# A fused DeltaNet / pooling / conv-MLP block on eight cores: the MLP's first tile reordered (gate normed ahead of h2, h2 in three operations, two high parts of w_down made in the last chain)

## The chip, the cores and the metric

The kernel runs as one program on the 8 cores of one Trainium2 chip. Each core computes 128 of the 1024 output tokens, and no core waits for another one. The metric is the device time in microseconds of the slowest core. In the texts, PE is TensorE, DVE is VectorE, ACT is ScalarE, POOL is GpSimd and SP is SyncE.

## The reference

Per layer (there is one), with D = 1024 and D_FF = 2816 = 22 x 128:

```python
h = rmsnorm(x, norm1_w)
proj = h @ w_in
o_a = gated_deltanet(...)                 # 4 heads, chunked delta rule
o_b = multiscale_pool(proj[..., c_a:], ...)
x = x + concatenate([o_a, o_b], -1) @ w_out
h = rmsnorm(x, norm2_w)
up = causal_dwconv(h @ w_up, ffn_conv_w) + ffn_conv_b   # width 3
gate, val = split(up, 2, axis=-1)
x = x + (silu(gate) * val) @ w_down
return rmsnorm(x, final_norm_w)
```

The change lies wholly between the last head's recurrence and the second of the 22 tiles of the MLP.

## The kernel before, in words

Every engine has its own instruction list, written out by hand, and runs it in order; the engines meet only at semaphores. A wait at the head of an engine's list holds back all that stands behind it. No planner places anything.

**Last chain.** After four passes over the heads, the chain of the last head (3) is left: 15 small steps in which PE and DVE take turns (`chain`, lines 1249 to 1269 for DVE, 1623 to 1638 for PE). PE fills its waits with the products of `cat` and `w_out` (line 1668). ACT runs `norm_o(0)` (lines 897 to 906) for heads 0 to 2 as the chain begins, then `evacuate_o(HEADS - 1)` (line 778), which copies the last head's output out of PSUM once the chain's last product is there, then `norm_o(1)` for that head: a square (L899), a sum over partitions on PE (`norm_sums(1)`, L1658), Ln (L903), Exp (L906). DVE multiplies `o_all` by the result (L1344) and by the gate `z_all` (L1348) into `cat`; both inputs of L1344 lie in SBUF. Only then can PE do its last eight products of `w_out`, behind its remaining filler.

**Residual and second norm.** For three groups of rows DVE adds the residual (L1353) into `x2` and makes `x2_w`, which is `x2` times `norm2_w`, row tile by row tile (L1358). PE forms the gate half of tile 0 of the up-projection from `x2_w`, unnormed (L1828), then the sum of squares (L1834), a transpose of `x2` (L1838), and the value half of tile 0 (L1864, e = 1). ACT makes `rstd2` (L923, L925), loads the table of Silu (L926), and copies the transposed residual to `res` (L928, 128x1024). DVE zeroes `rstd2` where no token is (L1362), makes `h2` from `x2`, `norm2_w` and `rstd2` in eight operations of 128x130 (L1365), and only then multiplies both halves of tile 0 by `rstd2` into `up_first` (L1371).

**The MLP's tiles.** For each of the 22 tiles g (128 hidden features) PE does the up-projection (L1864, two halves of 8 products each) and then the down-projection of the tile before, `down(g - 1)`: 6 products of 128x512 (L1418 to L1420), with high and low parts of both operands. A tile's elementwise work is `tap0` on ACT (L949, one for each half), two taps on DVE for each half (L1383), Silu on ACT (L953), the product of gate and value on DVE (L1388), the high part on ACT (L957) and the low part on DVE (L1391). For tile 0 `tap0` and the taps read `up_first` in SBUF; for every other tile they read PSUM. The high part of the tile's slice of `w_down` is a copy on ACT, `make_down_hi(g)` (L938, 128x1024), its low part a subtraction on POOL (L656) from SBUF to SBUF. POOL has nothing to do from the last head's preparation until the first of them.

**Weights.** SP issues `ring_up(g)` (L455, 1 MB) and `ring_down(g)` (L458, 512 KB) into a ring of five slots. The first five pairs are issued right behind the late part of `w_out`, at the start of the last chain; `w_up` of tile g + 5 waits for both up-projections of tile g, `w_down` of tile g + 5 for the low part of tile g.

The order on ACT before the change, around the first tile:

```python
norm_o(0)
evacuate_o(HEADS - 1)
...
act.preload_act_table(ACT.Silu)
act.wait_ge(S["resT_mm"], 1)
act.activation(res[:, :], bank(4, 2), ACT.Copy)
make_down_hi(0)
for g in range(FT): ...     # tap0 twice, Silu, act_hi, make_down_hi(g + 1)
```

Of the kernel before, what the change touches and what calls it, by code (L numbers as in the profile page):

```python
# [23 lines left out]
ALU = mybir.AluOpType  # L24
ACT = mybir.ActivationFunctionType

CORES = 8
P = 128
# [6 lines left out]
FFN_CONV = 3  # L35
LEAD = FFN_CONV - 1
WIN = P + LEAD
# [10 lines left out]
RING = 5  # L48
# [3 lines left out]
COL_NORM1, COL_NORM2, COL_CONV, COL_FFN_W = 0, 8, 16, 64  # L52
FT = 22
COL_FFN_B = COL_FFN_W + 2 * FT * FFN_CONV
# [14 lines left out]
NG = len(GROUPS)  # L69
# [65 lines left out]
def block_program(nc, xT, w_in, w_ba, cols_in, a_log, dt_bias, pos, pool_w, w_out, w_up, w_down,  # L135
# [3 lines left out]
    KT = D // P  # L139
# [9 lines left out]
    with ExitStack() as ctx:  # L149
        def sb(name, shape, dt=F32):  # L150
            return ctx.enter_context(nc.sbuf_tensor(name, shape, dt))

        def sem(name):
            return ctx.enter_context(nc.semaphore(name))
# [9 lines left out]
        def ring_up(g):  # L164
            at = (g % RING) * SLOT
            return ring[:, at:at + 2 * D].rearrange("p (e k n) -> p e k n", e=2, k=KT)

        def ring_down(g):
            at = (g % RING) * SLOT + 2 * D
            return ring[:, at:at + D]  # L170
# [29 lines left out]
        beta_m = sb("beta_m", [P, SEQ])  # L200
# [35 lines left out]
        cols = sb("cols", [P, COLS])  # L236
# [50 lines left out]
        x2 = x_win  # L287
        sq2 = cat
        h2 = kv[:, :, :].rearrange("p j t -> p (j t)")[:, 0:KT * WIN].rearrange("p (k t) -> p k t", k=KT)
        rstd2 = rstd_row[:, 0:WIN]  # L290
        down_hi, down_lo = slab_hi, slab_lo
        act_hi = rwin_hi[:, :].rearrange("p (s t) -> p s t", s=2)
        act_lo = rwin_lo[:, :].rearrange("p (s t) -> p s t", s=2)
        up_c = raw[:, 0, 0:6 * P].rearrange("p (s e t) -> p s e t", s=3, e=2)
# [5 lines left out]
        x2_w = [beta_m[:, k * WIN:(k + 1) * WIN] for k in range(KT - 1)] + [t1[:, 0:WIN]]  # L300
        up_first = raw[:, 1, 3 * P:3 * P + 2 * WIN].rearrange("p (e t) -> p e t", e=2)
# [5 lines left out]
        def bank(b, n=1):  # L307
            return ps[:, b * BANK:(b + n) * BANK]
# [4 lines left out]
        down_in = [sem(f"down_in{s}") for s in range(RING)]  # L313
# [13 lines left out]
        S = {n: sem(n) for n in names}  # L327
# [333 lines left out]
        def _(act):  # L661
# [114 lines left out]
            def evacuate_o(h):  # L776
                act.wait_ge(S["o_mm"], h + 1)
                act.activation(o_all[:, h, :], bank(6)[:, 2 * P:2 * P + WIN], ACT.Copy).then_inc(S["o_evac"], 1)
# [48 lines left out]
            for step in PREP:  # L827
# [4 lines left out]
                elif step == "kk":  # L832
                    act.wait_ge(S["cum_mm"], 1)
                    act.activation(ex[:, :, :, :].rearrange("p a h b -> p (a h b)"), bank(6)[:, 0:3 * HEADS * TT],
                                   ACT.Exp).then_inc(S["ex_done"], 1)
            for h in range(HEADS):
                for s, (step, _) in enumerate(STEPS):
                    slabs_to(splits_wanted(h, s))
                    if step.startswith("level"):
# [37 lines left out]
                    elif step == "vT_odd":  # L877
# [5 lines left out]
                        for n in range(TT // 2):  # L883
                            b = 2 * n + 1
                            last = act.activation(v_tok[h % 2][:, blk(b)], bank(5)[:, blk(n)], ACT.Copy,
                                                  scale=k_root[:, h, 0, b:b + 1])
# [8 lines left out]
            def norm_o(n):  # L895

                heads = NORM_HEADS[n]
                flat = o_sq[:, heads, :].rearrange("p h t -> p (h t)")
                act.activation(o_sq[:, heads, :], o_all[:, heads, :], ACT.Square).then_inc(S["osq_done"], 1)  # L899
                if n == 0:  # L900
                    act.preload_act_table_set(LN_EXP_SET)
                act.wait_ge(S["osum_mm"], n + 1)
                act.activation(flat, bank(NORM_BANK)[:, 0:(heads.stop - heads.start) * WIN], ACT.Ln,  # L903
                               scale=1.0 / P, bias=eps_b[:, :]).then_inc(S["oln"], 1)
                act.wait_ge(S["oln"], n + 1)
                act.activation(o_sq[:, heads, :], o_sq[:, heads, :], ACT.Exp, scale=-0.5).then_inc(S["o_r"], 1)  # L906

            act.wait_ge(S["o_evac"], HEADS - 1)

            act.wait_ge(S["l_done"], 3 * HEADS)  # L910
            norm_o(0)
            evacuate_o(HEADS - 1)
            act.wait_ge(S["o_evac"], HEADS)
            norm_o(1)
# [9 lines left out]
            act.wait_ge(S["ln2"], 1)  # L924
            act.activation(rstd2[:, :], rstd2[:, :], ACT.Exp, scale=-0.5).then_inc(S["rstd2_done"], 1)  # L925
            act.preload_act_table(ACT.Silu)  # L926
            act.wait_ge(S["resT_mm"], 1)
            act.activation(res[:, :], bank(4, 2), ACT.Copy).then_inc(S["res_done"], 1)  # L928

            def make_down_hi(g):  # L930
                act.wait_ge(down_in[g % RING], 16 * (g // RING + 1))
                if g >= 2:

                    act.wait_ge(S["down_mm"], g - 1)
                else:

                    act.wait_ge(S["dense_done"], NG)
                act.activation(down_hi[:, g % 2, :], ring_down(g), ACT.Copy).then_inc(S["down_hi_done"], 1)  # L938


            make_down_hi(0)
            for g in range(FT):
                for e in range(2):
                    up = bank(up_bank(g, e)) if g else up_first[:, e, :]
                    act.wait_ge(*((S["up_mm"], 2 * g + e + 1) if g else (S["normed2"], e + 2)))
                    if g >= 3:
                        act.wait_ge(S["act_done"], g - 2)
                    c = COL_FFN_W + (e * FT + g) * FFN_CONV
                    act.activation(up_c[:, g % 3, e, :], up[:, LEAD:WIN], ACT.Identity,  # L949
                                   scale=cols[:, c + 2:c + 3], bias=cols[:, COL_FFN_B + e * FT + g:][:, 0:1])\  # L950
                        .then_inc(S["tap0"], 1)
                act.wait_ge(S["tap_step"], 4 * g + 2)
                act.activation(up_c[:, g % 3, 0, :], up_c[:, g % 3, 0, :], ACT.Silu).then_inc(S["gate_silu"], 1)  # L953
                act.wait_ge(S["act_done"], g + 1)
                if g >= 2:
                    act.wait_ge(S["down_mm"], g - 1)
                act.activation(act_hi[:, g % 2, :], act_t[:, g % 3, :], ACT.Copy).then_inc(S["act_hi_done"], 1)  # L957
                if g + 1 < FT:
                    make_down_hi(g + 1)
            act.preload_act_table_set(LN_EXP_SET)  # L960
            for n in range(2):
# [10 lines left out]
        def _(dve):  # L972
# [302 lines left out]
            held = ""  # L1275
            for h in range(HEADS):
                for s, (step, _) in enumerate(STEPS):
                    evacuate_to(groups_done(h, s))
                    if step == "vT_even":
# [81 lines left out]

            dve.tensor_tensor(rstd2[:, 0:LEAD], rstd2[:, 0:LEAD], live[:, :], ALU.mult).then_inc(S["normed2"], 1)  # L1362
            dve.wait_ge(S["normed2"], 1)
            for k in range(KT):
                dve.scalar_tensor_tensor(h2[:, k, :], x2[:, k, :], cols[:, COL_NORM2 + k:COL_NORM2 + k + 1], rstd2[:, :],  # L1365
                                         ALU.mult, ALU.mult).then_inc(S["h2_done"], 1)


            for e in range(2):
                dve.wait_ge(S["up_mm"], e + 1)  # L1370
                dve.tensor_tensor(up_first[:, e, :], bank(up_bank(0, e))[:, 0:WIN], rstd2[:, :], ALU.mult)\  # L1371
                   .then_inc(S["normed2"], 1)
            for g in range(FT):
                for e in range(2):
                    c = COL_FFN_W + (e * FT + g) * FFN_CONV
                    y = up_c[:, g % 3, e, :]
                    up = bank(up_bank(g, e)) if g else up_first[:, e, :]
# [17 lines left out]
            for n in range(2):  # L1395
                c = slice(n * BANK, (n + 1) * BANK)
# [5 lines left out]
            for n in range(2):  # L1402
                c = slice(n * BANK, (n + 1) * BANK)
# [5 lines left out]
        def _(pe):  # L1409
# [432 lines left out]
            def down(g):  # L1842
                pe.wait_ge(S["down_lo_done"], g + 1)
                pe.wait_ge(S["act_lo_done"], g + 1)
                if g == 0:
                    pe.wait_ge(S["res_done"], 1)
                for n in range(2):
                    c = slice(n * BANK, (n + 1) * BANK)
                    last = split_product(bank(4 + n), act_hi[:, g % 2, :], act_lo[:, g % 2, :], down_hi[:, g % 2, c],
                                         down_lo[:, g % 2, c], g == 0, g == FT - 1)  # L1850
                last.then_inc(S["down_mm"], 1)
# [3 lines left out]
            for g in range(FT):  # L1855
                pe.wait_ge(up_in[g % RING], 16 * (g // RING + 1))
                for e in range(2) if g else (1,):
                    if g >= 2:

                        pe.wait_ge(S["tap_step"], 4 * (g - 2) + 2 * e + 2)  # L1860
                    for k in range(KT):
                        if g == 1 and e == 0:
                            pe.wait_ge(S["h2_done"], KT + k + 1)
                        last = pe.matmul(bank(up_bank(g, e))[:, 0:WIN], ring_up(g)[:, e, k, :], h2[:, k, :] if g else x2_w[k],  # L1864
                                         start=(k == 0), stop=(k == KT - 1))
                    last.then_inc(S["up_mm"], 1)
                if g:
                    down(g - 1)
# [40 lines left out]
def up_bank(g, e):  # L1909
    return 2 * (g % 2) + e  # L1910
# [58 lines left out]
```

## Time and profile before

| | us |
|---|---|
| median of 3 runs | 398.89 |
| the runs | 397.33, 398.89, 413.7 |
| the profiled execution, its own time | 397.99 |
| its span, slowest core (core 1) | 396.3 |
| spans of the eight cores | 390.3 to 396.3 |

The rows below all come from the profiled execution. Its time lies 1.7 us above the span of its slowest core: launch and end, outside all rows. A row of the timeline gives start, duration, engine, line, operation, tiles and shape, and in brackets how long the engine stood idle before it and who ended that. Of matmuls in 32 bits each shows as two instructions. The granted clock of PE (PEclk) is 1.00 at 2.4 GHz and 0.50 at 1.2 GHz.

### The profile page before, as it was taken

The page shows a single profiled execution, that of the slowest core. Times are in us where ns is not written, and L with a number is a line of the kernel's source. Part 1 is how long each engine was busy: PE and PEld are TensorE (multiplying, and loading weights), DVE is VectorE, ACT ScalarE, POOL GpSimd, SP SyncE. Part 2 cuts the span into 40 slices and gives each one's busy share as a digit, 9 for nine tenths or more (in the row PEclk, how much of TensorE's full clock was granted, in tenths as well). Part 3 has the DMA queues.
Part 4 walks back from the last instruction along what each step waited for, and adds up shares of the span by engine and source line. Part 5 has one row for each costly group of instructions (what it writes and reads, how often), then busy time and mean ns, then how long its engine had stood idle before and what let it go on. Part 6 is the DMA issues. An engine that isn't in the chain of part 4 may idle for free.

```text
span 396.3 us, 9039 instructions; the slowest of 8 cores (390.3 to 396.3 us)
## 1 busy us (share of the span) xinstructions
PE 358.4 (90%) x3666; PEld 309.1 (78%) x3666; DVE 243.2 (61%) x556; ACT 180.0 (45%) x357; POOL 153.5 (39%) x184
## 2 busy tenths in 40 slices
PE   0789998699999998899989989999799999999992
PEld 0556886578878787687888879899699999999991
DVE  7899897684976848949585663425733333333333
ACT  2884248135546344343644516413544444444443
POOL 8518456910891225800044210000444444444440
PEclk9999999699999989999999999999899999999998
DMA  7931100100920012000034212899978999998001
GB/s 214 326 145 56 53 2 1 55 2 6 337 86 2 2 56 105 2 2 4 2 108 147 68 56 56 239 338 330 327 246 308 319 309 320 322 319 310 35 0 53
DMA packets 13033, 56.13 MB, mean 142 GB/s; under 512 B 1728, under 2 KB 3008, under 8 KB 9920
## 3 DMA queue, kind: packets, MB, share of 16 engines
q1 hardware_dynamic: 12704, 55.40, 41.5%
q8 instruction: 29, 0.48, 0.5%
q10 hardware_dynamic: 288, 0.16, 0.4%
q14 instruction: 12, 0.10, 0.1%
HBM read 55.03 MB, written 0.52 MB: 140 GB/s over the span
## 4 chain that ended last, share of the span: by engine, by line
PE 68%; DVE 15%; DMA 6%; issue 5%; ACT 5%; POOL 1%; SPq 0%; DVEq 0%
PE ps L1554 19%; PE ps L1864 18%; PE ps L1458 3%; PE ps L1418 3%; DMA big<-in_w_out 3%; DVE rstd_row L1026 3%; PE ps L1420 3%; PE ps L1419 3%; PE ps L1668 3%; DMA big<-in_xT 2%; PE ps L1565 2%; PE ps L1628 2%; PE ps L1638 1%; PE ps L1510 1%; PE ps L1517 1%
## 5 line engine op out<-in xcount | busy, mean ns | idle before, releaser
L656 POOL TENSOR_TENSOR slab_lo<-ring,slab_hi 128x1024 fp32r<-128x1024 f32 x22 | 51.9, 2358 | 101.0 <-ACT slab_hi L938 101.0
L1864 PEld LDWEIGHTS ps<-kv,ring 128*128 128x128 f32 x672 | 78.9, 191 | 1.9
L1864 PE MATMUL ps<-kv,ring 128*128 128x130 f32 x672 | 79.0, 275 | 0.0
L1383 DVE SCALAR_TENSOR_TENSOR raw<-ps,cols,raw 128x128 f32<-128x128 f32 x84 | 29.4, 351 | 53.1 <-ACT raw L949 51.6
L1554 PE MATMUL ps<-xw_hi,slab_hi 128*128 128x512 f32 (+1 forms) x120 | 49.6, 413 | 0.0
L1554 PE MATMUL ps<-xw_hi,slab_lo 128*128 128x512 f32 (+1 forms) x120 | 48.0, 400 | 0.0
L1554 PE MATMUL ps<-xw_lo,slab_hi 128*128 128x512 f32 (+1 forms) x120 | 47.8, 398 | 0.0
L552 POOL TENSOR_TENSOR gam<-gam,beta_m 128x256 f32<-128x256 f32 x16 | 11.4, 744 | 69.4 <-ACT gam L746 69.4
L949 ACT ACTIVATE raw<-ps,cols 128x128 f32<-128x128 f32 x42 | 19.1, 457 | 33.9 <-PE ps L1864 33.9
L412 DVE SCALAR_TENSOR_TENSOR kv<-raw,cols,kv 128x1023 f32<-128x1023 f32 (+2 forms) x24 | 33.6, 1399 | 0.3
L1554 PE MATMUL ps<-xwn,stage 128*128 128x146 f32 x176 | 26.8, 295 | 0.4 <-DMA stage<-in_w_in 0.4
L844 ACT ACTIVATE t<-ps 128x128 f32<-128x128 f32 (+1 forms) x24 | 7.1, 297 | 44.1 <-PE ps L1458 29.5
L1554 PEld LDWEIGHTS ps<-xw_hi,slab_hi 128*128 128x128 f32 x120 | 23.4, 195 | 4.4 <-issue 0.2
L1554 PEld LDWEIGHTS ps<-xw_hi,slab_lo 128*128 128x128 f32 x120 | 23.3, 194 | 4.3 <-issue 0.2
L1554 PEld LDWEIGHTS ps<-xw_lo,slab_hi 128*128 128x128 f32 x120 | 23.1, 192 | 4.6
L1554 PEld LDWEIGHTS ps<-xwn,stage 128*128 128x128 f32 x176 | 24.1, 195 | 0.9 <-issue 0.6
L517 POOL TENSOR_TENSOR slab_lo<-stage,slab_hi 128x256 fp32r<-128x256 f32 x24 | 19.3, 834 | 10.0 <-ACT slab_hi L672 9.5
L938 ACT ACTIVATE slab_hi<-ring 128x1024 fp32r<-128x1024 f32 x22 | 22.9, 1041 | 0.0
L1418 PE MATMUL ps<-slab_hi,rwin_hi 128*128 128x512 f32 x44 | 19.7, 448 | 3.5 <-issue 2.5
L1419 PE MATMUL ps<-slab_hi,rwin_lo 128*128 128x512 f32 x44 | 17.9, 406 | 0.0
L1420 PE MATMUL ps<-slab_lo,rwin_hi 128*128 128x512 f32 x44 | 17.9, 406 | 0.0
L1668 PE MATMUL ps<-cat,big 128*128 128x130 f32 x128 | 17.3, 277 | 0.1
(308 smaller groups left out, 731.0 us busy)
## 6 DMA issues: line engine op xcount, KB each, us to landing
ring<-in_w_up SPq DMA_DIRECT2D x22, 1024.0 KB, 7.1
ring<-in_w_down SPq DMA_DIRECT2D x22, 512.0 KB, 8.1
stage<-in_w_in SPq DMA_DIRECT2D x20, 512.0 KB, 3.6
big<-in_xT SPq DMA_DIRECT2D x8, 512.0 KB, 12.2
big<-in_w_out SPq DMA_DIRECT2D x1, 2560.0 KB, 12.9
big<-in_w_out SPq DMA_DIRECT2D x1, 1536.0 KB, 10.3
xwn<-in_xT SPq DMA_DIRECT2D x1, 520.0 KB, 4.3
inverse<-in_final_norm_w SPq DMA_DIRECT2D x1, 512.0 KB, 25.4
```

The lines of the kernel that those rows point to most:

```text
L412: engine.scalar_tensor_tensor(y, src, w, y, ALU.mult, ALU.add).then_inc(done, 1)
L517: last = pool_.tensor_tensor(slab_lo[:, m % 2, c], stage[:, SPLIT_SLABS[m] % 2, c], slab_hi[:, m % 2, c].bitcast(F32), ALU.subtract)
L656: pool_.tensor_tensor(down_lo[:, g % 2, :], ring_down(g), down_hi[:, g % 2, :].bitcast(F32), ALU.subtract)\
L938: act.activation(down_hi[:, g % 2, :], ring_down(g), ACT.Copy).then_inc(S["down_hi_done"], 1)
L949: act.activation(up_c[:, g % 3, e, :], up[:, LEAD:WIN], ACT.Identity, scale=cols[:, c + 2:c + 3], bias=cols[:, COL_FFN_B + e * FT + g:][:, ...
L1383: dve.scalar_tensor_tensor(y, up[:, LEAD - tap:WIN - tap], cols[:, c + LEAD - tap:c + LEAD - tap + 1], y, ALU.mult, ALU.add)\
L1418: pe.matmul(out_, w_hi, a_hi, start=first, stop=False)
L1419: pe.matmul(out_, w_lo, a_hi, start=False, stop=False)
L1420: return pe.matmul(out_, w_hi, a_lo, start=False, stop=final)
L1554: last = pe.matmul(dst, w, a, start=(u == 0), stop=(u == UNITS[g] - 1))
L1668: last = pe.matmul(bank(b)[:, (m - first) * WIN:(m - first + 1) * WIN], wo[:, m, k, :], cat[:, k, :], start=(m == first and k == HEADS), s ...
L1864: last = pe.matmul(bank(up_bank(g, e))[:, 0:WIN], ring_up(g)[:, e, k, :], h2[:, k, :] if g else x2_w[k], start=(k == 0), stop=(k == KT - 1))
```

## The change

On ACT, `make_down_hi` of tiles 0 and 1 moves from the first MLP tile to the place behind `norm_o(0)`, ahead of `evacuate_o(HEADS - 1)`; the `tap0` of tile 0's gate half moves ahead of the copy to `res`. On DVE, the gate half of tile 0 is multiplied by `rstd2` first, then `h2` is made in three operations (4, 3 and 1 row tiles) from `x2_w` and `rstd2`, then the value half is multiplied. PE waits for the three by new counts.

```diff
--- before.py
+++ after.py
@@ -908,7 +908,29 @@
             act.wait_ge(S["o_evac"], HEADS - 1)
 
             act.wait_ge(S["l_done"], 3 * HEADS)
+            def tap0(g, e):
+                up = bank(up_bank(g, e)) if g else up_first[:, e, :]
+                act.wait_ge(*((S["up_mm"], 2 * g + e + 1) if g else (S["normed2"], e + 2)))
+                if g >= 3:
+                    act.wait_ge(S["act_done"], g - 2)
+                c = COL_FFN_W + (e * FT + g) * FFN_CONV
+                act.activation(up_c[:, g % 3, e, :], up[:, LEAD:WIN], ACT.Identity,
+                               scale=cols[:, c + 2:c + 3], bias=cols[:, COL_FFN_B + e * FT + g:][:, 0:1])\
+                    .then_inc(S["tap0"], 1)
+
+            def make_down_hi(g):
+                act.wait_ge(down_in[g % RING], 16 * (g // RING + 1))
+                if g >= 2:
+
+                    act.wait_ge(S["down_mm"], g - 1)
+                else:
+
+                    act.wait_ge(S["dense_done"], NG)
+                act.activation(down_hi[:, g % 2, :], ring_down(g), ACT.Copy).then_inc(S["down_hi_done"], 1)
+
             norm_o(0)
+            for g in range(2):
+                make_down_hi(g)
             evacuate_o(HEADS - 1)
             act.wait_ge(S["o_evac"], HEADS)
             norm_o(1)
@@ -924,38 +946,20 @@
             act.wait_ge(S["ln2"], 1)
             act.activation(rstd2[:, :], rstd2[:, :], ACT.Exp, scale=-0.5).then_inc(S["rstd2_done"], 1)
             act.preload_act_table(ACT.Silu)
+            tap0(0, 0)
             act.wait_ge(S["resT_mm"], 1)
             act.activation(res[:, :], bank(4, 2), ACT.Copy).then_inc(S["res_done"], 1)
 
-            def make_down_hi(g):
-                act.wait_ge(down_in[g % RING], 16 * (g // RING + 1))
-                if g >= 2:
-
-                    act.wait_ge(S["down_mm"], g - 1)
-                else:
-
-                    act.wait_ge(S["dense_done"], NG)
-                act.activation(down_hi[:, g % 2, :], ring_down(g), ACT.Copy).then_inc(S["down_hi_done"], 1)
-
-
-            make_down_hi(0)
             for g in range(FT):
-                for e in range(2):
-                    up = bank(up_bank(g, e)) if g else up_first[:, e, :]
-                    act.wait_ge(*((S["up_mm"], 2 * g + e + 1) if g else (S["normed2"], e + 2)))
-                    if g >= 3:
-                        act.wait_ge(S["act_done"], g - 2)
-                    c = COL_FFN_W + (e * FT + g) * FFN_CONV
-                    act.activation(up_c[:, g % 3, e, :], up[:, LEAD:WIN], ACT.Identity,
-                                   scale=cols[:, c + 2:c + 3], bias=cols[:, COL_FFN_B + e * FT + g:][:, 0:1])\
-                        .then_inc(S["tap0"], 1)
+                for e in range(2) if g else (1,):
+                    tap0(g, e)
                 act.wait_ge(S["tap_step"], 4 * g + 2)
                 act.activation(up_c[:, g % 3, 0, :], up_c[:, g % 3, 0, :], ACT.Silu).then_inc(S["gate_silu"], 1)
                 act.wait_ge(S["act_done"], g + 1)
                 if g >= 2:
                     act.wait_ge(S["down_mm"], g - 1)
                 act.activation(act_hi[:, g % 2, :], act_t[:, g % 3, :], ACT.Copy).then_inc(S["act_hi_done"], 1)
-                if g + 1 < FT:
+                if 0 < g < FT - 1:
                     make_down_hi(g + 1)
             act.preload_act_table_set(LN_EXP_SET)
             for n in range(2):
@@ -1361,12 +1365,13 @@
 
             dve.tensor_tensor(rstd2[:, 0:LEAD], rstd2[:, 0:LEAD], live[:, :], ALU.mult).then_inc(S["normed2"], 1)
             dve.wait_ge(S["normed2"], 1)
-            for k in range(KT):
-                dve.scalar_tensor_tensor(h2[:, k, :], x2[:, k, :], cols[:, COL_NORM2 + k:COL_NORM2 + k + 1], rstd2[:, :],
-                                         ALU.mult, ALU.mult).then_inc(S["h2_done"], 1)
-
-
             for e in range(2):
+                if e:
+                    for lo, hi in ((0, 4), (4, KT - 1)):
+                        dve.tensor_tensor(h2[:, lo:hi, :], beta_m[:, lo * WIN:hi * WIN].rearrange("p (k t) -> p k t", t=WIN),
+                                          rstd2.unsqueeze(1).to_broadcast([P, hi - lo, WIN]), ALU.mult)\
+                           .then_inc(S["h2_done"], 1)
+                    dve.tensor_tensor(h2[:, KT - 1, :], x2_w[KT - 1], rstd2[:, :], ALU.mult).then_inc(S["h2_done"], 1)
                 dve.wait_ge(S["up_mm"], e + 1)
                 dve.tensor_tensor(up_first[:, e, :], bank(up_bank(0, e))[:, 0:WIN], rstd2[:, :], ALU.mult)\
                    .then_inc(S["normed2"], 1)
@@ -1860,7 +1865,7 @@
                         pe.wait_ge(S["tap_step"], 4 * (g - 2) + 2 * e + 2)
                     for k in range(KT):
                         if g == 1 and e == 0:
-                            pe.wait_ge(S["h2_done"], KT + k + 1)
+                            pe.wait_ge(S["h2_done"], KT + (1 if k < 4 else 2 if k < KT - 1 else 3))
                         last = pe.matmul(bank(up_bank(g, e))[:, 0:WIN], ring_up(g)[:, e, k, :], h2[:, k, :] if g else x2_w[k],
                                          start=(k == 0), stop=(k == KT - 1))
                     last.then_inc(S["up_mm"], 1)
```

`beta_m` holds the first seven row tiles of `x2_w`, `t1` the eighth.

## Rows read from the trace of the kernel before

**Rows 1.** The page's head, core 1.

```profile
span 396.3 us, 9039 instructions; the slowest of 8 cores (390.3 to 396.3 us)
```

**Rows 2.** Spans of the cores: us, mean granted clock of PE.

```profile
core 7: 394.0 us, clock 0.983
```

**Rows 3.** The chain that ended last: start us, us, what.

```profile
286.77 4.00 PE ps L1864 x32
...
292.17 3.58 PE ps L1864 x32
```

**Rows 4.** The timeline of core 1, 275 to 285 us, all engines.

```profile
276.00 1.28 ACT L926 ACT_TABLE_LOAD   x1
...
276.21 2.21 DVE L1365 SCALAR_TENSOR_TENSOR kv<-xwn,cols,rstd_row 128x130 f32<-128x130 f32 x8
277.29 1.02 ACT L928 ACTIVATE wT<-ps 128x1024 f32<-128x1024 f32 x1
...
277.73 3.74 PE L1864 MATMUL ps<-kv,ring 128*128 128x130 f32 x32
...
279.16 0.87 ACT L949 ACTIVATE raw<-raw,cols 128x128 f32<-128x128 f32 x2
279.34 2.35 POOL L656 TENSOR_TENSOR slab_lo<-ring,slab_hi 128x1024 fp32r<-128x1024 f32 x1 [46.46 <-ACT slab_hi L938]
279.68 3.20 DVE L1383 SCALAR_TENSOR_TENSOR raw<-raw,cols 128x128 f32<-128x128 f32 x4 [0.86 <-ACT raw L949]
...
283.58 0.29 DVE L1391 TENSOR_TENSOR rwin_lo<-raw,rwin_hi 128x128 fp32r<-128x128 f32 x1 [0.38 <-ACT rwin_hi L957]
...
283.97 0.66 PE L1418 MATMUL ps<-slab_hi,rwin_hi 128*128 128x512 f32 x1 [2.50 <-issue]
```

**Rows 5.** Line 1383, core 1: duration in ns, min/median/max, of its two forms.

```profile
L1383 DVE SCALAR_TENSOR_TENSOR raw<-ps,cols,raw x84: 343/351/352, 284.9 to 386.4; 128x128 f32<-128x128 f32 x84
L1383 DVE SCALAR_TENSOR_TENSOR raw<-raw,cols x4: 347/352/2165, 279.7 to 282.5; 128x128 f32<-128x128 f32 x4
```

**Rows 6.** Core 1 by stretches: busy us by engine, PEclk, DMA share, GB/s.

```profile
284.00:287.50 3.50, 3.50 (x11) 2.92 (x12) 2.14 (x6) 1.87 (x6) 2.38 (x1) 0.51 0.94 362
```

**Rows 7.** Core 7 by stretches; columns as rows 6.

```profile
152.30:155.70 3.40, 3.40 (x14) 3.01 (x13) 2.47 (x8) 0.62 (x2) 0.24 (x1) 0.50 0.48 154
280.60:286.60 6.00, 3.53 (x25) 3.29 (x26) 4.04 (x12) 2.94 (x8) 2.56 (x2) 1.00 0.89 322
```

**Rows 8.** DVE by line and shape, core 1: busy, mean ns.

```profile
L1344 DVE TENSOR_TENSOR o_all<-o_all,gam 128x390 f32<-128x390 f32 x1 | 0.6, 556 | 0.0
```

**Rows 9.** The timeline of core 1, 265 to 269 us: the chain's end.

```profile
265.45 0.28 ACT L778 ACTIVATE o_all<-ps 128x130 f32<-128x130 f32 x1 [11.97 <-PE ps L1636]
265.76 0.31 ACT L899 ACTIVATE gam<-o_all 128x130 f32<-128x130 f32 x1
...
266.59 0.39 PE L1658 MATMUL ps<-gam,ones_r 128*128 128x130 f32 x2
...
267.76 0.29 DVE L1344 TENSOR_TENSOR o_all<-o_all,gam 128x130 f32<-128x130 f32 x1 [3.12 <-ACT gam L906]
...
268.09 0.35 DVE L1348 SCALAR_TENSOR_TENSOR cat<-o_all,cols,z_all 128x130 f32<-128x130 f32 x1
```

**Rows 10.** Issue of the second w_down slice, core 1, in the timeline.

```profile
249.32 0.53 SPq L458 DMA_DIRECT2D ring<-in_w_down  x1
```

**Rows 11.** That issue in the DMA view: us from issue to landing.

```profile
ring<-in_w_down SPq DMA_DIRECT2D x1, 512.0 KB, 16.6
```

**Rows 12.** The same issue and ACT's last evacuation, core 7.

```profile
248.56 0.50 SPq L458 DMA_DIRECT2D ring<-in_w_down  x1
...
264.54 0.28 ACT L778 ACTIVATE o_all<-ps 128x130 f32<-128x130 f32 x1 [11.98 <-PE ps L1636]
```

**Rows 13.** Core 7's issue in the DMA view.

```profile
ring<-in_w_down SPq DMA_DIRECT2D x1, 512.0 KB, 17.8
```

**Rows 14.** PE on core 7 at 151 us, behind idle time.

```profile
150.98 0.46 PE L1628 MATMUL ps<-state,wT 128*128 128x128 f32 x2 [2.03 <-DVE state L1269]
```

## The prediction

> **What bounds the kernel now.** I read the page's head first: the slowest core needs 396.3 us, and the execution's own time of 397.99 us lies 1.7 us above that span [rows 1]. The spans of the cores come next: core 7 stands at 394.0, so a cost that falls there and not on core 1 can take over the end [rows 2]. The chain that ended last is PE almost without a break from 277 us on. Its tile is 3.58 us of up-projection and 1.40 us of down-projection (from 286.77 + 4.00 to 292.17), 4.98 us together [rows 3]. The one hole is in front of the first down-projection, and the timeline shows how it arises [rows 4]: PE has its second tile done at 281.47 (277.73 + 3.74) and begins `down(0)` at 283.97, after 2.50 us of nothing. What ends last there is the low part L1391, done at 283.87. It is late because the four taps L1383 took 3.20 us and not 1.4. By the two forms of that line, one tap with both inputs in SBUF took 2165 ns, the form fed from PSUM never over 352 ns in 84 [rows 5]. The long one began at 279.68, inside POOL's subtraction L656 (279.34 to 281.69), and ended with it. So DVE stood behind POOL.
>
> The hole costs more than itself. From 284.0 to 287.5 the granted clock is 0.51, the lower level of 1.2 GHz, right behind the 2.50 us of idle PE [rows 4, 6]. From 283.97 to 290.77 one tile takes 6.80 us where 4.98 is the usual, so 1.8 us more [rows 3, 4]. On core 7 PE works 3.53 of the 6.00 us around the same place, so the hole is there, but the clock stayed at 1.00, the level of 2.4 GHz [rows 7].
>
> **The gate first, and h2 in three.** Before, DVE runs eight operations of 0.276 us each (2.21 together) ahead of the two multiplications of tile 0 [rows 4]. After, it runs one multiplication (0.28), then 520, 390 and 130 elements a partition, then the other multiplication. The trace has 390 elements from two SBUF tiles at 556 ns and 130 at 0.29 us [rows 8, 9]. 520 is not shown: no less than 0.56 and no more than twice that, 1.11; I take 0.70 (0.56 and half the step from 130 to 390, as an estimate), near the row of 390. The three make about 1.5 us, 0.7 less than the eight. PE's second tile waits for the first of them until about 277.2 and gets there at 277.7, so it does not stand.
>
> **The order on ACT.** The table load ends at 277.28. The gate's `tap0` (0.43) then runs at once, the copy to `res` follows (1.02) until 278.8, then the value's `tap0` until 279.2; DVE has both halves normed by 278.3 [rows 4]. The taps of the gate run inside the copy. Nothing of POOL runs here any more, so the last two taps cost 0.35 each [rows 5] and end at 280.0; the product (0.29), the high part (0.31) and the low part (0.29), with the hand-overs as they are now, end at about 281.0. PE comes free at 281.47. The margin is 0.4 to 0.5 us, and it hides the whole first tile; even the upper bound of 1.11 for the 520 elements moves only the value's normalization to 278.7, still before the copy to `res` is over. If the cover failed, each 0.1 us over the margin would cost 0.1. The hole of 2.5 us goes, and with it the clock's reason to fall: 2.5 + 1.8 = 4.3 us on core 1, 2.5 on core 7. Behind it PE's products are the bound at once.
>
> **The two high parts in the last chain.** This part costs. `make_down_hi(1)` waits until the second slice of `w_down` has landed, and behind it in ACT's list stands `evacuate_o(3)`, for which the second norm of the heads, the last eight products of `w_out` and all of the MLP wait. The slice is issued at 249.32 and lands 16.6 us later, at 265.9 [rows 10, 11]; the evacuation begins at 265.45 now [rows 9]. With a copy of 1.04 us and hand-overs of 0.08 it would begin at 267.04, 1.6 later. On core 7 the slice lands at 248.56 + 17.8 = 266.4, the evacuation starts at 264.54 now and 267.5 then: 2.9 later [rows 12, 13]. The first slice lands earlier and its copy lies in ACT's idle time of 11.97 us [rows 9].
>
> How much of this reaches the path? The square ends at 266.07 and its sum starts at 266.59, with PE busy in between, so PE absorbs some 0.4 [rows 9]. But POOL's subtraction of 2.35 us starts as soon as the copy is done, 0.05 after the evacuation begins, and the product L1344 has two SBUF inputs [rows 4, 9]. By the tap of rows 5 it stands until POOL is done: `cat` is ready 2.41 + 0.15 + 0.39 = 2.95 us after the evacuation begins, where now it is ready 268.44 - 265.45 = 2.99 after it. So the 0.4 is gone again, and but for 0.1 of slack on PE the delay passes whole: 1.5 us on core 1, 2.8 on core 7. The chain's own operations on DVE also meet POOL (the first slice, about 262 to 264.3), but each has a PSUM input, as the 84 taps have that were never stretched [rows 5]; nothing for those, and at most the 2.35 us of one subtraction if that were wrong, which core 7 would hide behind its 2.9.
>
> Of L1344 the trace shows a case like it: a tap with two SBUF inputs held until POOL ended [rows 5]. The Trainium skill, page SBUF — State Buffer, section Who interferes with whom, says it as a rule: a DVE instruction with two SBUF inputs contends with a GpSimd instruction that reads SBUF, and the one that starts later is fully blocked; one with a single SBUF input does not. It speaks for moving POOL's work away from the first taps and against putting it in front of L1344; by the rule the delay is the one of the sum, and by a reading in which L1344 is not held it would be some 0.2 us smaller, since PE's sum and its filler (0.4 + 1.6 us) then end last.
>
> SP changes little: `w_down` of tile 5 waits for POOL's first low part and is issued up to 4 us earlier, behind the same `w_up`. It is needed 20 us later.
>
> **The sum.** Core 1: 396.3 - 4.3 + 1.5 = 393.5. Core 7: 394.0 - 2.5 + 2.8 = 394.3, the new slowest. With 1.7 around it the execution would take 396.0. It was 397.99 itself, 0.9 under the median shown and 0.1 under the mean of the two lower runs; I forecast 396.3 us, its own range 395.0 to 397.4.
>
> **Rivals.**
> 1. The new stall lowers the clock (0.18). PE now stands 1.2 us (core 1) to 2.5 us (core 7) before the sum of squares of the last head. For it: core 7 shows 2.03 us of idle PE and then the clock at 0.50 for 3.4 us [rows 7, 14]. Against it: the same core keeps 1.00 behind its 2.50 us at 281 [rows 7]. Price on core 7 half of those 3.4 us, 1.7: 394.3 + 1.7 + 1.7 = 397.7.
> 2. The slice lands later still, slower than before (0.13). From the landing on, every microsecond is paid whole on the core where it is latest. Waits of 16.6 and 17.8 us for one transfer are 1.2 apart between two cores [rows 11, 13]; twice that on top, 2.4 us, gives 394.3 + 2.4 + 1.7 = 398.4. It decides from 2.0 us on. Against it: nothing in the change adds a transfer ahead of the slice.
> 3. The landing costs nothing (0.12): transfers come 3 us earlier, or the wait is hidden in a way I do not see. Core 1 is then at 392.0, core 7 at 391.5, the time 393.7.
> 4. The hole stays in part (0.12): the margin of 0.4 us fails by 1 us, by a hand-over on ACT that is longer than now, so the change does only half of what it says. 396.0 + 1.0 = 397.0, and the lower clock may stay too.
>
> **How the numbers follow.** My forecast has 0.45. The range from 393.9 to 399.2 takes in all rivals' centres; later landings beyond it, and cases not named, are the 2 in 10 left. No case reaches 2% (8 us), which is about what a measurement of this kernel can tell from no change: faster by over 2% 0.03, within 2% 0.94, slower 0.03.
>
> **What would show it.** In the profile of the changed kernel: PE without idle time between the second tile and `down(0)`, and the clock at 1.00 there; four taps of L1383 from SBUF at 0.35 each; ACT's evacuation waiting for the copy of the second slice, 1.6 us later than now on core 1 against the chain; L1344 longer than 0.29 us and ending with POOL; PE standing at L1658. The forecast is wrong if PE still waits for the low part of tile 0, if the evacuation starts on time, or if the slowest core has lost its clock at the stall.

## The result, and the profile after

The changed kernel has a median of 396.3 us over 9 runs, against 398.89 us before; the ratio is 0.994, with a 95% interval of 0.9919 to 0.996. On a second chip it was 0.9951 (0.9932 to 0.997). So it is faster by 0.3 to 0.8%, far below 2%. Some executions of most versions are 10 to 45 us longer because the cores of one die, or of both, run at a lower clock; the ratios and the medians of the last table leave them out (without them the two medians above are 396.06 and 398.48 us), and where the kernel before had only such executions beside an experiment (e1 to e8), or the experiment itself (e1), there is no ratio and the stretches below decide.

The profiled execution took 396.44 us. Its page begins, and its cores show:

```profile
span 394.7 us, 9035 instructions; the slowest of 8 cores (388.6 to 394.7 us)
```

```profile
core 0: 388.6 us, clock 0.987
core 1: 394.1 us, clock 0.978
...
core 4: 394.7 us, clock 0.977
core 5: 389.5 us, clock 0.986
...
core 7: 390.7 us, clock 0.983
```

Core 4 is the slowest, not core 7. The chain that ended last on core 4 (start us, us, what) shows what the change has put into the path:

```profile
249.38 17.80 DMA ring<-in_w_down
267.20 1.06 ACT slab_hi L929
268.25 0.17 ACT o_all L778
268.45 0.32 ACT gam L899
268.81 0.50 PE ps L1663 x2
...
270.09 0.76 DVE o_all L1348
270.87 0.36 DVE cat L1352
271.27 0.95 PE ps L1673 x6
272.32 0.57 DVE xwn L1357
...
278.87 5.37 PE ps L1869 x48
284.24 0.23 PE ps L1423
...
285.64 3.58 PE ps L1869 x32
```

The slice of `w_down` lands at 267.18, ACT copies it, and only then evacuates the last head. Before, that evacuation was released by PE's product [rows 9]. Further down, from 278.87 on, PE has no break, where it stood 2.50 us before [rows 4]. The same stretch in the timeline of core 4:

```profile
268.33 2.35 POOL L656 TENSOR_TENSOR slab_lo<-ring,slab_hi 128x1024 fp32r<-128x1024 f32 x1 [2.36 <-ACT slab_hi L929]
...
268.81 0.49 PE L1663 MATMUL ps<-gam,ones_r 128*128 128x130 f32 x2 [0.36 <-ACT gam L899]
...
270.09 0.74 DVE L1348 TENSOR_TENSOR o_all<-o_all,gam 128x130 f32<-128x130 f32 x1 [3.74 <-ACT gam L906]
...
272.32 0.56 DVE L1357 TENSOR_TENSOR xwn<-xwn,ps 128x390 f32<-128x390 f32 x1 [1.10 <-PE ps L1673]
...
279.19 1.17 DVE L1371 TENSOR_TENSOR kv<-beta_m,rstd_row 128x520 f32<-128x520 f32 x2
...
283.32 0.29 DVE L1396 TENSOR_TENSOR rwin_lo<-raw,rwin_hi 128x128 fp32r<-128x128 f32 x1 [0.38 <-ACT rwin_hi L961]
...
284.00 0.48 PE L1423 MATMUL ps<-slab_hi,rwin_hi 128*128 128x512 f32 x1
```

Three things are to be seen. L1348 (L1344 before) takes 0.74 us, not 0.29 [rows 9], and ends at 270.83, 0.15 after POOL's 268.33 + 2.35. The low part of tile 0 is ready at 283.61, 0.39 us ahead of the first down-projection, which no longer has an idle note in front of it, where it had 2.50 us [rows 4]. And the operations of 520 and 390 elements take 1.17 us together. The taps, by form (ns, min/median/max), have lost their long one [rows 5]:

```profile
L1388 DVE SCALAR_TENSOR_TENSOR raw<-ps,cols,raw x84: 349/351/353, 283.7 to 384.8; 128x128 f32<-128x128 f32 x84
L1388 DVE SCALAR_TENSOR_TENSOR raw<-raw,cols x4: 342/350/352, 280.9 to 282.3; 128x128 f32<-128x128 f32 x4
```

**A ruler for the experiments.** The time of the slowest of eight cores carries the luck of each core's clock in earlier stages. The rows of one core cut the rest of its way into four stretches, which differ by 0.02 us at most between cores (the last by 0.5) wherever nothing is late and the clock stays high: from the start of head 2's evacuation (L778, 247.44 on core 4) to that of head 3's (268.16), from there to the first residual addition (272.32), from there to the first `down(0)` product (284.00), and from there to the end of the span (394.7). In us, lowest and highest of the eight cores in each profiled execution:

| kernel | to head 3's evacuation | to the residual | to `down(0)` | to the end | all four |
|---|---|---|---|---|---|
| before | 19.02-19.03 | 4.10 | 14.42-14.43 | 110.7-112.5 | 148.2-150.0 |
| changed | 19.02-21.69 | 4.10-5.36 | 11.68 | 110.7-110.8 | 145.5-149.5 |
| e1 (cores 4 to 7) | 19.02-19.04 | 4.10 | 14.15-14.17 | 110.8-112.5 | 148.1-149.8 |
| e2 | 19.03-21.36 | 4.10-4.17 | 12.12-12.13 | 110.7-110.8 | 146.0-148.3 |
| e3 | 19.02-19.33 | 4.10 | 11.68-11.69 | 110.7-110.9 | 145.5-146.1 |
| e4 | 19.02-19.76 | 4.10 | 12.11-12.12 | 110.7-111.0 | 146.0-146.9 |
| e5 | 19.02-19.27 | 4.10 | 12.44-12.45 | 110.7-111.0 | 146.3-146.6 |
| e6 | 19.02-21.90 | 3.71-5.36 | 11.68 | 110.7-110.8 | 145.5-149.7 |
| e7 | 19.02-19.03 | 4.10 | 11.68 | 110.7-111.0 | 145.5-145.9 |
| e8 | 20.87-24.54 | 4.16-6.33 | 11.68 | 110.7-110.8 | 147.5-153.3 |

So the change takes 2.75 us off every core in front of `down(0)`, and about 1.6 us more behind it on the four cores (1, 4, 5, 6) whose clock had fallen there (110.7 for 112.2 to 112.5). It gives 0 to 2.7 us of it back in the first stretch, and on core 1 another 1.3 in the second.

What the stretches leave out is large too. On core 4 head 2's evacuation began at 243.45 us before and at 247.44 in the changed kernel, 4.0 us later, in stages that the change does not touch; on core 1 it began 1.8 us earlier. That difference, and not the change, makes core 4 the slowest of this execution.

### The profile page after: what moved, and what is told of

It is laid out like the page before. It is cut to its first block, busy times and chain, and to the rows that moved or that the text cites. A ratio compares the mean times of both kernels' runs of the same rounds, so it can differ in the third digit from the quotient of the medians.

```text
span 394.7 us, 9035 instructions; the slowest of 8 cores (388.6 to 394.7 us)
## 1 busy us (share of the span) xinstructions
PE 357.2 (90%) x3666; PEld 308.2 (78%) x3666; DVE 239.1 (61%) x551; ACT 180.0 (46%) x357; POOL 152.9 (39%) x184
## 4 chain that ended last, share of the span: by engine, by line
PE 71%; DVE 11%; DMA 8%; ACT 4%; issue 4%; SPq 1%; DVEq 0%
PE ps L1559 22%; PE ps L1869 20%; DMA ring<-in_w_down 5%; PE ps L1463 3%; DMA big<-in_xT 3%; DVE rstd_row L1030 3%; PE ps L1423 3%; PE ps L1424 2%; PE ps L1425 2%; PE ps L1570 2%; PE ps L1612 1%; PE ps L1515 1%; PE ps L1522 1%; PE ps L1633 1%; PE ps L1643 1%
## 5 line engine op out<-in xcount | busy, mean ns | idle before, releaser
L1559 PE MATMUL ps<-xwn,stage 128*128 128x146 f32 x176 | 28.7, 309 | 1.1 <-DMA stage<-in_w_in 1.1
L1559 PEld LDWEIGHTS ps<-xwn,stage 128*128 128x128 f32 x176 | 25.8, 207 | 1.5 <-issue 1.2
```

The costliest lines, as they stand in the source:

```text
L1559: last = pe.matmul(dst, w, a, start=(u == 0), stop=(u == UNITS[g] - 1))
```

## The experiments

**e1: the orders on DVE and ACT alone.** The diffs are against the changed kernel:

```diff
-            for g in range(2):
-                make_down_hi(g)
             evacuate_o(HEADS - 1)
...
+            make_down_hi(0)
             for g in range(FT):
...
-                if 0 < g < FT - 1:
+                if g < FT - 1:
                     make_down_hi(g + 1)
```

> The change's orders on DVE and ACT alone; both high parts of w_down stay in the MLP's first tile. Theory A (the hole in front of the first down-projection comes from POOL's subtraction holding DVE's taps that read SBUF twice): the gate's taps are now done before POOL starts, but the value's first tap starts about 0.4 us into the subtraction of 2.36 us and takes some 2.1 us, so the hole stays at 2.2 to 2.5 us and the time is that of the kernel before within 0.3 us (ratio 0.999 to 1.001). Rival B (the order on DVE and ACT is what closes the hole): the hole falls below 1 us and the time by 1.5 us or more (ratio 0.996 or less).

It has no ratio; the table has the stretches of cores 4 to 7, whose mean granted clock was 0.975 to 0.984 (0.927 to 0.938 on the others). The timeline of core 4 up to `down(0)`:

```profile
280.69 2.35 POOL L656 TENSOR_TENSOR slab_lo<-ring,slab_hi 128x1024 fp32r<-128x1024 f32 x1 [46.86 <-ACT slab_hi L929]
...
281.03 2.55 DVE L1387 SCALAR_TENSOR_TENSOR raw<-raw,cols 128x128 f32<-128x128 f32 x2 [1.19 <-ACT raw L917]
...
284.67 0.69 PE L1422 MATMUL ps<-slab_hi,rwin_hi 128*128 128x512 f32 x1 [2.23 <-issue]
```

The two taps of the value take 2.55 us inside and behind POOL's subtraction, and PE stands 2.23 us: theory A. The stretch to `down(0)` is 0.27 us shorter than before, no more, and behind the hole the clock still fell on core 4 (112.5 us to the end), as on four cores before.

**e2: the two early high parts alone.** `h2` in eight operations first, both `tap0` behind the copy to `res`, as before:

```diff
-            tap0(0, 0)
...
+            for k in range(KT):
+                dve.scalar_tensor_tensor(h2[:, k, :], x2[:, k, :], cols[:, COL_NORM2 + k:COL_NORM2 + k + 1], rstd2[:, :],
+                                         ALU.mult, ALU.mult).then_inc(S["h2_done"], 1)
             for e in range(2):
-                if e:
...
```

> Both high parts of w_down in the last chain, the orders on DVE and ACT as before (h2 in eight operations first). Theory A: with POOL out of the way the four taps take 0.35 us each and the low part of tile 0 is ready 0.1 to 0.2 us before PE needs it, so the hole is gone, PE's stand at the last head's sum is as in the changed kernel, and the ratio is that of the changed kernel (0.994) within 0.001. Rival B: a hole of 0.5 to 2 us stays and the ratio is 0.996 to 1.000.

The timeline of core 0:

```profile
277.65 2.21 DVE L1368 SCALAR_TENSOR_TENSOR kv<-xwn,cols,rstd_row 128x130 f32<-128x130 f32 x8
...
280.63 1.39 DVE L1384 SCALAR_TENSOR_TENSOR raw<-raw,cols 128x128 f32<-128x128 f32 x4 [0.36 <-ACT raw L917]
...
283.11 0.47 PE L1419 MATMUL ps<-slab_hi,rwin_hi 128*128 128x512 f32 x1 [0.19 <-issue]
```

The four taps take 1.39 us instead of 3.20 [rows 4], without any reordering. The stretch to `down(0)` is 12.12 us: 2.31 of the 2.75 us come from the early high parts, and my expectation that nothing would be left of the hole was 0.44 us too good. That 0.44 is the worth of the new order once POOL is out of the way. The median was 397.68 us.

**e3: only the first high part early.**

```diff
-            for g in range(2):
-                make_down_hi(g)
+            make_down_hi(0)
             evacuate_o(HEADS - 1)
...
-                if 0 < g < FT - 1:
+                if g < FT - 1:
```

> The changed kernel, but only the first high part in the last chain; the second is made in the first tile, as before. Theory A (the wait of ACT for the second slice of w_down costs what the evacuation of the last head comes later): the evacuation starts 0.03 us after its product on every core, PE does not stand at the last head's sum, the hole stays closed, and the slowest core is 1.5 to 2 us below the changed kernel: ratio 0.989 to 0.991. Rival C (that delay is hidden or given back later): ratio 0.994 as the changed kernel. In the second tile the product of gate and value may be held by POOL for some 1 us, with 1 us or more to spare before PE needs its low part.

Its runs in the comparison took 394.02, 394.45 and 395.42 us. Timeline of core 1:

```profile
264.36 0.28 ACT L778 ACTIVATE o_all<-ps 128x130 f32<-128x130 f32 x1 [5.43 <-PE ps L1640]
...
266.67 0.29 DVE L1347 TENSOR_TENSOR o_all<-o_all,gam 128x130 f32<-128x130 f32 x1 [3.12 <-ACT gam L906]
```

PE's product releases the evacuation again, the norm's product takes 0.29 us, and all eight cores need 145.5 to 146.1 us. In the second tile POOL holds the product of gate and value (0.82 us instead of 0.29 on core 4), and PE does not wait for it.

**e4: e2 and e3 together**, the old orders with one early high part.

> Only the first high part in the last chain, and the orders on DVE and ACT as before the change. Measured in the trace from the start of head 2's evacuation to the end of the span, kernels so far give 148.2 (before, full clock), 145.5 (e3) and 148.1 at most (e2). Theory A: the two savings add, so this kernel has 12.12 us from the first residual addition to the first down-projection, as e2, against 11.68 with the new order, and 145.9 to 146.0 us in all on every core. If the new order is worth nothing once POOL is out of the way: 145.5. Ratio to the kernel before 0.990 to 0.992.

It came out at 12.11 to 12.12 us before `down(0)`, as e2; its four runs took 394.32 to 395.97 us. The savings add. Six cores needed 146.0 to 146.2 us in all, close to the 145.9 to 146.0 expected, core 7 146.3 and core 4 146.9. Core 4 lost 0.7 us of it in the first stretch, where PE stood 1.03 us for the late part of `w_out`; that wait does not come from this edit, for PE stands as long on core 4 of the changed kernel and 0.6 us on core 4 of e3.

**e5: the second high part behind the last head's norm.**

```diff
+            make_down_hi(0)
             evacuate_o(HEADS - 1)
             act.wait_ge(S["o_evac"], HEADS)
             norm_o(1)
+            make_down_hi(1)
```

> As e3, but the second high part is made right behind the norm of the last head, in ACT's idle time. POOL's second subtraction then runs for 2.36 us from about 0.5 us after cat is ready, beside the three operations of x2_w that have one SBUF tensor input and a column (L1358 before). If only operations with two SBUF inputs are held, those take 0.23 to 0.29 us each and the ratio is that of e3 (0.989 to 0.991). If these one-input operations are held as well (the Trainium skill, page SBUF - State Buffer, section Who interferes with whom, has tensor_scalar contend in its 2-port mode), the first stands up to 1.0 us and the ratio is 0.002 to 0.003 above that of e3.

Timeline of core 2:

```profile
268.01 2.35 POOL L656 TENSOR_TENSOR slab_lo<-ring,slab_hi 128x1024 fp32r<-128x1024 f32 x1 [3.89 <-ACT slab_hi L929]
...
269.40 1.44 DVE L1362 TENSOR_SCALAR beta_m<-xwn,cols 128x130 f32<-128x130 f32 x3
...
270.60 0.91 PE L1833 MATMUL ps<-beta_m,ring 128*128 128x130 f32 x6 [0.78 <-DVE beta_m L1362]
...
271.35 0.68 DVE L1362 TENSOR_SCALAR beta_m<-xwn,cols 128x130 f32<-128x130 f32 x3
```

The three operations that meet POOL take 1.44 us, the next three 0.68. Of the 1.44, the first takes 1.05 alone: it starts at 269.40 and ends at 270.45, 0.09 behind POOL's 268.01 + 2.35. So the one-input operation is held too. The addition L1357 between, fed from PSUM, takes 0.56 us beside POOL, as it did in the changed kernel without it. The stretch to `down(0)` grows by 0.76 us, 12.44 for 11.68, 0.002 of the time, as the second reading had it; its runs in the comparison took 394.89 to 396.24 us. The Trainium skill (SBUF — State Buffer, Who interferes with whom) lists `tensor_scalar` among the operations that can take the shared ports in their 2-port mode; this run agrees, with 0.76 us. The prediction gave the rule without that exception, as if one SBUF input were always safe. Its sum does not hang on this, since the operations that it counted as free each had a PSUM input.

**e6: POOL's second subtraction waits for x2_w.**

```diff
             for g in range(FT):
+                if g == 1:
+                    pool_.wait_ge(S["h2_done"], KT)
                 pool_.wait_ge(S["down_hi_done"], g + 1)
```

> The changed kernel, but POOL's second subtraction waits until DVE has made all of x2_w. Theory: on cores where the evacuation is late, the product with the norm (L1348) takes 0.29 us instead of 0.74 and the way from the last evacuation to the first residual addition falls from 4.16 us by 0.1 to 0.2, since PE's sum and its filler then end last; nothing else moves (19 to 22 us to the evacuation, 11.68 us behind). If POOL's hold had cost more than that, the fall is larger, up to 0.45.

Timeline of core 1:

```profile
267.43 0.49 PE L1665 MATMUL ps<-gam,ones_r 128*128 128x130 f32 x2 [1.66 <-ACT gam L901]
...
268.71 0.30 DVE L1350 TENSOR_TENSOR o_all<-o_all,gam 128x130 f32<-128x130 f32 x1 [5.04 <-ACT gam L908]
```

The product takes 0.30 us, and the second stretch is 3.72 us on the four cores that were clearly late and at full clock (1, 3, 6, 7), 0.44 less than 4.16: the upper case, not the 0.1 to 0.2 I had expected. Core 4, later still, fell to half clock (5.36). The wait for the landing remained, and the one run took 397.39 us.

**e7: the slice issued earlier.** Both parts early as in the changed kernel, but on SP:

```diff
+            sp.dma_start(ring_up(0).rearrange("p e k n -> p (e k n)"), w_up[0]).then_inc(up_in[0], 16)
+            sp.dma_start(ring_down(0), w_down[0]).then_inc(down_in[0], 16)
+            sp.dma_start(ring_down(1), w_down[1]).then_inc(down_in[1], 16)
+            sp.dma_start(ring_up(1).rearrange("p e k n -> p (e k n)"), w_up[1]).then_inc(up_in[1], 16)
...
```

> The changed kernel, with the second slice of w_down issued ahead of the second slice of w_up. Theory A (what costs is the wait for the landing, not the 1.04 us of ACT's copy or POOL's subtraction): the slice lands some 3 us earlier, ACT's copy is over before the last head's product on all cores, the evacuation starts on time, and the way from head 2's evacuation to the end is 145.5 to 145.8 us on all cores, as e3. Rival C (the copy or POOL costs by itself, or the later w_up slice is waited for): 1 us or more stays on most cores.

ACT's row on core 0:

```profile
262.16 1.06 ACT L933 ACTIVATE slab_hi<-ring 128x1024 fp32r<-128x1024 f32 x1 [8.28 <-DMA ring<-in_w_down]
263.44 1.06 ACT L933 ACTIVATE slab_hi<-ring 128x1024 fp32r<-128x1024 f32 x1 [0.22 <-DMA ring<-in_w_down]
265.84 0.28 ACT L782 ACTIVATE o_all<-ps 128x130 f32<-128x130 f32 x1 [1.34 <-PE ps L1645]
```

Same copies, same subtractions, same engines: the slice lands earlier (and the second slice of `w_up` 512 KB later, which nothing waits for), and the delay is gone on all eight cores (19.02 to 19.03 us). The four runs took 394.05 to 394.62 us.

**e8: the slice issued later**, behind the third slice of `w_up`.

> The changed kernel, with the second slice of w_down issued behind the third slice of w_up, so 1 MB later. Theory A: the landing comes 3 to 4.5 us later than in the changed kernel, and the evacuation of the last head and the whole rest with it, one for one: 19.0 us from evacuation to evacuation become 22 to 26 on every core, and the time is 399 to 401 us. A stand of PE of 3 us and more may bring the half clock behind it. Rival C: the delay is partly given back, and the stretches behind the evacuation become shorter than 4.16 and 11.68 us.

Timeline of core 4:

```profile
270.97 1.06 ACT L934 ACTIVATE slab_hi<-ring 128x1024 fp32r<-128x1024 f32 x1 [7.33 <-DMA ring<-in_w_down]
271.94 0.26 ACT L783 ACTIVATE o_all<-ps 128x130 f32<-128x130 f32 x1
...
272.59 0.80 PE L1668 MATMUL ps<-gam,ones_r 128*128 128x130 f32 x2 [4.80 <-ACT gam L904]
```

The first stretch rose to 20.87 to 24.54 us (core 5 stayed below the 22 expected), nothing was given back behind it, and PE stood 4.80 us here. The one run took 402.19 us, 1.2 us beyond the expected 399 to 401; on six cores the clock fell behind the stand, and the second stretch took 5.3 to 6.33 us there instead of 4.16.

**The changed kernel, e3 and e7 again on one chip**, five rounds each:

> The changed kernel once more, beside the next two on one chip: ratio to the kernel before 0.994 (0.991 to 0.997). The evacuation of the last head is again late on most cores, by an amount that differs from core to core (0 to 2.7 us).

> e3 once more: ratio 0.989 to 0.991, median 1 to 2 us below the changed kernel's on this chip, 145.5 us from head 2's evacuation to the end on nearly all cores. If the gain of e3 in its few runs was chance, the median is within 0.5 us of the changed kernel's.

> e7 once more: both high parts early and in time. The stretches are those of e3, so ratio and median are those of e3 within 0.5 us: the second early part brings nothing of its own when its slice is in time.

| | median us | ratio to before | 95% interval | all four stretches, us |
|---|---|---|---|---|
| changed (e9) | 396.55 | 0.9951 | 0.9932-0.997 | 145.5-149.6 |
| e3 (e10) | 394.40 | 0.9903 | 0.9874-0.9933 | 145.5-146.0 |
| e7 (e11) | 394.87 | 0.9913 | 0.9884-0.9941 | 145.5-145.7 |

The kernel before had 398.55 us beside them. In e9 six of eight cores were late, by 0.7 to 2.8 us. Both versions without the wait are 1.7 to 2.2 us below the changed kernel by their medians, though the intervals still overlap, by a hair for e3; in the stretches, the difference on late cores is plain. The two are 0.5 us apart, within the half microsecond expected. Either beats both kernels, and the change with one early high part is the simpler one.

## Where the prediction was right and where it was not, point by point

**The hole and its cause.** Held. Taps of 0.35 us, the low part ready 0.39 us early (0.4 to 0.5 was forecast), no idle time before `down(0)`, in all profiles with the early part and the new order; with the early part and the old order (e2, e4) 0.2 us of idle time are left. e1 and e2 separate the causes: orders alone 0.27 us, early parts alone 2.31 us, both 2.75 us. The forecast had put the whole saving down as one sum and had not asked for the share of each; the reordering is the smaller part, 0.27 us alone and 0.44 on top of the early parts.

**Its size.** 2.5 us and 1.8 us for the clock were forecast, 4.3 together. The stretches give 2.75 and 1.5 to 1.7, again 4.2 to 4.5. The split was off: by starts alone, PE needs 6.24 us from the second tile to `down(0)` before [rows 4] and 3.50 after (280.50 to 284.00 on core 4), so the modelled end of the last matmul hid 0.25 us of the idle time.

**h2 in three.** 0.70 + 0.56 us were taken for the two larger operations; 1.17 us were measured for both with their overlap. It had room, as expected.

**The wait for the landing.** This was the costly step, and the right one: e7 and e8 move only the issue of the slice and move the delay with it, down to nothing and up by 1.9 to 5.5 us. On the two cores that I had worked out, the delay was to be 1.6 (core 1) and 2.9 us (core 7). It measured 2.7 and 0.7 us, 1.7 on the slowest core 4, and 0 to 2.7 over all cores. Which core is late is not a property of the core: in e9 the delay is again 2.8 us on core 1, but 1.7 on core 7 and nothing on core 3, which was 2.3 us late in the first profile. The sum took one execution's landings as given; the range of the delay was near (0 to 2.7 us for 1.6 to 2.9), but neither the core nor its size on the slowest one was.

**How it reaches the path.** Whole, as forecast: 4.16 us from evacuation to residual against 4.10. The side remark was wrong. Without POOL's hold I put 0.2 us less, with PE's filler as the last to end; e6 shows 0.44 us less. There `cat` is ready 2.61 us after the evacuation begins (2.99 before), and the way from evacuation to residual is 3.72 us (4.10 before), shorter by the same 0.38. So `cat` still ends last, and the filler earlier than I had it.

**Rival 1** (the stall lowers the clock) did happen, on single cores. Core 1 in the profile after stood 2.02 us and then ran at half clock:

```profile
267.00 0.49 PE L1663 MATMUL ps<-gam,ones_r 128*128 128x130 f32 x2 [2.02 <-ACT gam L899]
```

```profile
267.50:270.90 3.40, 3.40 (x18) 3.40 (x18) 1.09 (x2) 0.68 (x2) 1.36 (x1) 0.50 0.98 354
```

It cost 1.2 us (5.36 for 4.16), not 1.7. Cores 3 and 6 stood 1.6 us and kept their clock. It did not set the first profile's time, but in e9 core 1 had it too and was the slowest, with 395.3 us. Rivals 2 and 4 did not occur, rival 3 on two cores of eight (0 and 5), which do not set the time. The prediction says that its range takes in the centres of all rivals; that of rival 3, 393.7, lies below the 393.9 where it begins, and the chances given add up to 1.00, which leaves nothing for the cases not named.

**The sum.** 396.0 for the profiled execution, measured 396.44; 396.3 for the median, measured 396.3. That they meet so closely is luck. The mechanism held, but the sum was made of other terms than the execution: for core 7 it had 394.3 and 390.7 were measured, for core 1 393.5 and 394.1. The slowest was core 4, which came into the last chain 4.0 us later than before, gained 4.5 us and lost 1.75 to the delay. The delays change by up to 2.3 us from run to run on one core, and the stages ahead by more.

## What to carry to other kernels

An engine's idle time is not free for work that waits on a transfer: in an in-order list everything behind it inherits the landing, so compare the landing with the next item's release on every core and in more than one execution, and move the issue or leave the piece where it was. Before moving work off a crowded place, ask which other engine it holds there and whom it will hold in the new place: here POOL's subtraction held four different DVE operations in turn. And when a change has several parts, run each alone; here the first early high part brought most of the gain, and the second one took about half of it back.

## What the runs showed of the hardware that was not expected

Transfers issued in the same order land at different times against the same point of the program, though all eight cores do identical work: in e9 ACT was through with the copy of the second slice 1.0 us before the last head's product on core 3, and 2.8 us behind it on core 1. What sets this is open. A DVE operation with one SBUF tensor input and a column (128x130) was held by POOL in e5, the first of them for 0.77 us beyond its usual 0.28, while none with a PSUM input was in the rows read here: 84 taps of the changed kernel took 349 to 353 ns, and L1357 took 0.56 us beside POOL and without it. And the length of PE's stand did not decide whether half clock followed. A stand of 2.0 us was followed by it on core 1 of the changed kernel and ones of 1.6 us on cores 3 and 6 were not; in e8, 2.33 and 2.61 us were (cores 7 and 3) and 2.94 us on core 1 was not; of the kernel before, whose eight cores all stood 2.50 us, four kept 1.00.
